# Gate and up projections of six feed-forward layers: two of three partial products in one 512-column matmul

## The edit

The two parts of the activations lie in one tile. For the nine later blocks of each feed-forward layer, the upper weights of a tile are loaded once and multiplied with both parts of the activations in one matmul of 512 columns: columns 0 to 255 of a PSUM half bank receive hi x hi, columns 256 to 511 hi x lo. The lower weights go with the upper activations, 256 columns, into columns 0 to 255. Each half of 128 hidden columns has its own PSUM half bank, so a block takes four and two blocks take all eight. VectorE adds the two halves of the columns as it reads PSUM, for the gate into `sg` and for the up projection into `hf`; silu works in place in SBUF, and the product has both factors in SBUF.

```diff
-        xT = [sbuf("xT_hi", [P, KD, S], F32R), sbuf("xT_lo", [P, KD, S], F32R)]
+        xT_both = sbuf("xT", [P, 2, KD, S], F32R)
+        xT = [xT_both[:, 0], xT_both[:, 1]]
...
+            def both_halves(u, m, bk):
+                w, (_, tiles, _) = parts(u), units[u]
+                clear(bk)
+                for t in range(tiles):
+                    take(u, t)
+                    cols = slice(m * P, (m + 1) * P)
+                    if t == 0:
+                        e.matmul(half(bk), w[0][:, t, cols], xT_both[:, :, t, :], start=True, stop=False)
+                    e.matmul(half(bk)[:, 0:S], w[1][:, t, cols], xT[0][:, t, :], start=False, stop=False)
+                    if t:
+                        mm = e.matmul(half(bk), w[0][:, t, cols], xT_both[:, :, t, :], start=False, stop=t == tiles - 1)
+                if m:
+                    mm.then_inc(*psum_full.next(("unit", u)))
...
                 for c in range(2, FT):
-                    r = c % 2
                     for k in range(2):
...
                         for m in range(2):
-                            half_F(u0 + 2 * c + k, m, xT, 0, 2 * k + r)
-                    emptied[r] = [(act_step, (st, "silu", c))]
-                    emptied[2 + r] = [(dve_step, (st, "h", c))]
+                            bk = 4 * (c % 2) + 2 * k + m
+                            both_halves(u0 + 2 * c + k, m, bk)
+                            emptied[bk] = [(dve_step, (st, "gu"[k] + " sum", c))]
...
-                    silu(c, c % 2, ("unit", u0 + 2 * c))
+                    e.wait_ge(*dve_step.at((st, "g sum", c)))
+                    silu(c, f.sg[:, c % 2, :])
...
+                def halves_sum(c, k, dst):
+                    ps = bank[2 * (c % 2) + k][:, :].rearrange("p (m h n) -> p m n h", m=2, h=2)
+                    e.wait_ge(*psum_full.at(("unit", u0 + 2 * c + k)))
+                    e.reduce_sum(dst[:, c % 2, :].rearrange("p (m n) -> p m n", n=S), ps, AX.X).then_inc(*dve_step.next((st, "gu"[k] + " sum", c)))
...
+                    halves_sum(c, 0, f.sg)
                     lo_to(u0 + 2 * c + 5)
-                    gated(c, 2 + c % 2, ("unit", u0 + 2 * c + 1))
+                    halves_sum(c, 1, f.hf)
+                    own()
+                    e.wait_ge(*act_step.at((st, "silu", c)))
+                    e.tensor_tensor(f.hf[:, c % 2, :], f.hf[:, c % 2, :], f.sg[:, c % 2, :], ALU.mult).then_inc(*dve_step.next((st, "h", c)))
```

More of the change, by code:

```diff
@@ L962, in ffn, with silu @@
                 f, u0 = at[st], first[st]
[L964 to L968, removed]
+                def silu(c, src):
+                    e.activation(f.sg[:, c % 2, :], src, ACT.Silu).then_inc(*act_step.next((st, "silu", c)))
                 hand_on(before[st], 1)
-                silu(0, 0, (st, "g", 0))
+                e.wait_ge(*psum_full.at((st, "g", 0)))
+                silu(0, half(0))
                 for k in range(4):
                     hi_to(u0 + k + 4)
-                silu(1, 2, (st, "g", 1))
+                e.wait_ge(*psum_full.at((st, "g", 1)))
+                silu(1, half(2))
                 for c in range(2, FT):
```

## The program it belongs to

```python
D_MODEL = 1024
SEQ = 256
FFN_HIDDEN = D_FF = 2816

def swiglu(x, w_gate_up, w_down):                # first four layers
    g, u = jnp.split(x @ w_gate_up, 2, axis=-1)
    return (jax.nn.silu(g) * u) @ w_down

def swiglu_2(x, w1, w3, w2):                     # last two layers
    return (jax.nn.silu(x @ w1) * (x @ w3)) @ w2
```

## Baseline

| what | value |
|---|---|
| median of 3 runs | 2002.83 us (2001.84 to 2005.62) |
| profiled execution, its time | 1997.7 us |
| its span | 1995.9 us |
| PE busy | 1921.3 us (96%), 13026 matmuls |
| PEld busy | 1739.2 us (87%), 13026 weight loads |
| DVE busy | 1140.9 us (57%) |
| ACT busy | 907.8 us (45%) |
| mean granted clock of TensorE | 0.991 |
| mean DMA rate | 173 GB/s |
| chain that ended last, PE's share | 67% (L403 36%, L420 28%) |

### One profiled run, no edit

The page is one execution under the profiler, slowest core; times in us unless marked ns, Lnnn a source line. Parts: engine busy times, 40 slices in busy tenths (PEclk is TensorE's granted clock), DMA queues, the critical chain, the costliest instruction groups (busy, mean ns, idle before and its releaser), DMA issues.

```text
span 1995.9 us, 30674 instructions
## 1 busy us (share of the span) xinstructions
PE 1921.3 (96%) x13026; PEld 1739.2 (87%) x13026; DVE 1140.9 (57%) x1701; ACT 907.8 (45%) x1410; POOL 41.0 (2%) x62
## 2 busy tenths in 40 slices
PE   8999999979999998999999999999998998999998
PEld 5879987769998887998797999899987987889996
DVE  3665446646544667554565654565556857546543
ACT  3644443623443464444364444344445545445442
POOL 0000000000000000000000000000000000000000
PEclk9999999989999999999999999999999999999999
DMA  8636555525555642655573655475547325626651
GB/s 258 222 106 211 187 177 163 177 103 174 185 185 182 218 148 95 213 179 189 171 252 106 192 188 187 132 225 176 188 152 229 121 84 196 232 87 201 190 182 72
DMA packets 245967, 346.19 MB, mean 173 GB/s; under 512 B 9198, under 2 KB 211566, under 8 KB 245831
## 3 DMA queue, kind: packets, MB, share of 16 engines
q1 hardware_dynamic: 244816, 343.52, 52.8%
q10 hardware_dynamic: 918, 0.63, 0.1%
q0 software_dynamic: 96, 0.08, 0.0%
HBM read 343.07 MB, written 1.13 MB: 172 GB/s over the span
## 4 chain that ended last, share of the span: by engine, by line
PE 67%; DVE 6%; ACT 3%; issue 1%; POOL 1%; DMA 0%; DVEq 0%; POOLq 0%; ACTq 0%
PE bank L403 36%; PE bank L420 28%; DVE w_lo L1283 3%; ACT w_hi L893 1%; PE bank L434 1%; PE bank L567 1%; ACT c_p L991 1%; PE bank L602 0%; PE bank L557 0%; PE bank L858 0%; POOL c_stats L1809 0%; PE bank L843 0%; ACT c_square L1056 0%; DMA w_raw<-w_out 0%; DVE c_p L1524 0%
## 5 line engine op out<-in xcount | busy, mean ns | idle before, releaser
L1283 DVE TENSOR_TENSOR w_lo<-w_raw,w_hi 128x1024 fp32r<-128x1024 f32 (+1 forms) x618 | 719.7, 1207 | 603.6 <-ACT w_hi L893 602.4
L893 ACT ACTIVATE w_hi<-w_raw 128x1024 fp32r<-128x1024 f32 (+1 forms) x618 | 611.1, 1040 | 565.0 <-PE bank L403 272.5
L403 PE MATMUL bank<-xT_hi,w_hi 128*128 128x256 f32 x2496 | 712.4, 285 | 2.1 <-ACT b_silu_r L1095 2.1
L403 PE MATMUL bank<-xT_lo,w_hi 128*128 128x256 f32 x2496 | 706.9, 283 | 0.0
L403 PE MATMUL bank<-xT_hi,w_lo 128*128 128x256 f32 x2496 | 706.8, 283 | 0.0
L403 PEld LDWEIGHTS bank<-xT_hi,w_hi 128*128 128x128 f32 x2496 | 479.4, 192 | 12.0 <-issue 6.6
L403 PEld LDWEIGHTS bank<-xT_lo,w_hi 128*128 128x128 f32 x2496 | 479.5, 192 | 0.2
L403 PEld LDWEIGHTS bank<-xT_hi,w_lo 128*128 128x128 f32 x2496 | 479.6, 192 | 0.0
L420 PE MATMUL bank<-w_hi,xT_hi 128*128 128x256 f32 (+2 forms) x656 | 219.7, 335 | 14.0 <-DVE w_lo L1283 7.8
L420 PE MATMUL bank<-w_lo,xT_hi 128*128 128x256 f32 (+2 forms) x656 | 216.1, 329 | 0.0
L420 PE MATMUL bank<-w_hi,xT_lo 128*128 128x256 f32 (+2 forms) x656 | 215.6, 329 | 0.0
(11 more groups left out here) (271 smaller groups left out, 1775.7 us busy)
## 6 DMA issues: line engine op xcount, KB each, us to landing
w_raw<-ffn_w_gate_up SPq DMA_DIRECT2D x88, 1024.0 KB, 5.1
w_raw<-ffn_w SPq DMA_DIRECT2D x66, 1024.0 KB, 5.3
w_raw<-ffn_w_down SPq DMA_DIRECT2D x44, 1024.0 KB, 5.0
w_raw<-a_w_qkv SPq DMA_DIRECT2D x24, 1024.0 KB, 6.1
w_raw<-w_in SPq DMA_DIRECT2D x18, 1024.0 KB, 5.2
w_raw<-b_w_in SPq DMA_DIRECT2D x12, 1024.0 KB, 5.2
w_raw<-c_w_qkv SPq DMA_DIRECT2D x12, 1024.0 KB, 5.3
w_raw<-a_w_o SPq DMA_DIRECT2D x8, 1024.0 KB, 4.9
```

What stands on the lines that cost most here:

```text
L403: mm = e.matmul(ps[:, m, :], w[wi][:, t, m * P:(m + 1) * P], x[ai][:, k0 + t, :], start=t == 0 and i == 0, stop=t == tiles - 1 and i == 2)
L893: e.activation(w_hi[u % SPLIT_SLOTS][:, sl], raw[u % RAW_SLOTS][:, sl], ACT.Copy).then_inc(*w_hi_full.next((u, k)))
L1283: e.tensor_tensor(l, raw[u % RAW_SLOTS][:, sl], h.bitcast(F32), ALU.subtract).then_inc(*w_lo_full.next((u, k)))
```

## Measured

New time over old: 0.9904, so faster.

| | before | after |
|---|---|---|
| median | 2002.94 us (4 runs, 2001.84 to 2005.62) | 1983.82 us (4 runs, 1977.80 to 1986.96) |
| ratio, 95% interval | | 0.9904 (0.9888 to 0.9919) |
| span of the profiled execution | 1995.9 us | 1984.0 us |
| matmuls | 13026 | 11298 (1728 fewer) |
| VectorE busy | 1140.9 us | 1268.4 us |

The kernel is 1.0% faster, about 19 us. The forecast was 1993 us with a range down to 1987: the direction was right, the gain twice as large as forecast.

A forecast was written before the change was run, and what follows sets the result against it. The prediction took TensorE to bound the kernel where the change acts: 288 pairs saving 0.0057 us each give 1.64 us a layer, 9.8 us over six layers, hence 1993 us, range 1987 to 2001.

The forecast's parts named there:

- TensorE bounds the kernel there, and the whole saving reaches the end: Second feed-forward layer's gate and up stretch: PE busy all 97.90 us, no new TensorE wait, all 9.8 us saved on the chain.
- The number of joined matmuls, 1728: Feed-forward layers: 9 column blocks, 2 units, 2 halves and 8 tiles give 288 pairs a layer, over six layers.
- A join saves 5.7 ns: Later feed-forward blocks: 256 + 256 columns cost 0.240 us, 512 cost 0.2343, so each joined pair saves 0.0057 us.
- the time follows the columns almost alone: Joined feed-forward matmuls: streamed columns stay the same, so removing one weight load and one matmul in three saves only 0.0057 us.
- VectorE takes the sums without holding TensorE: Feed-forward blocks: two sums of 1024 elements, 1221 ns each, raise VectorE from 6.3 to about 8.7 us per 11.5 us block.
- The gap between the two activation blocks could cost 17 ns a matmul: Rival, joined matmuls' activation reads: 1728 breaks add about 20 us, kernel 2022 us; any slower result had chance 0.11.

## Review

### Why the prediction had the right direction and half of the gain

**The main cause, shown.** The change removes one of three matmuls, with its weight load, from every group (one weight tile and 128 hidden columns), on an engine that is busy all the time, and the two that stay, with the same 768 columns in all, take 349.8 ns where the three took 360.3 ns. 1728 groups x 10.5 ns are 18.1 us of the 19 us measured. With seven of eight joined matmuls split into two of 256 columns again, and the rest of the change kept, the kernel took 2000.74 us beside 1999.81 us of the kernel before (ratio 0.9999, 0.9988 to 1.0010), and its matmuls went back to 119 to 120 ns each.

**TensorE bounds the kernel there, and the whole saving reaches the end: right.** In the second layer's gate and up blocks TensorE was busy for all 97.90 us before and all 95.10 us after, at a granted clock of 1.00. From the first matmul of a layer's last 17 weight units of gate and up to the first of its down projection, all six layers took 98.0 us before and 95.1 us after, 2.85 us less in each.

**The number of joined matmuls, 1728: right.** The profile counts 13026 matmuls before and 11298 after.

**A join saves 5.7 ns: this is the step that failed.** The prediction added two prices, each read in a stream of one width: 0.120 us for a matmul of 256 columns and 0.2343 us for one of 512, the latter from the down projection, so 354.3 ns for the new group of 512 + 256. The group measured 349.8 ns; the term was 5.7 ns and is 10.5 ns, 9.8 us where it should have been 18.1. In the changed kernel a 512 does take 234 ns from start to start, and the 256 behind it takes 116 instead of 120; with eight of 512 ahead of eight of 256 it is the 512s that are cheaper. So neither price carries over into the mixed stream, and why the group is 4.5 ns cheaper than their sum stays open. Nor was 234.3 ns the only price on hand: the trace of the kernel before has the same shape 7 ns cheaper in the opening of a mixer, where six of them pass in 358.29 - 356.93 = 1.36 us, 227 ns each (TensorE's order of time):

```profile
356.93 0.39 PE L420 MATMUL bank<-w_hi,xT_hi 128*128 128x512 f32 x1
357.15 0.39 PE L420 MATMUL bank<-w_lo,xT_hi 128*128 128x512 f32 x1
357.38 0.39 PE L420 MATMUL bank<-w_hi,xT_lo 128*128 128x512 f32 x1
357.61 0.39 PE L420 MATMUL bank<-w_hi,xT_hi 128*128 128x512 f32 x1
357.83 0.39 PE L420 MATMUL bank<-w_lo,xT_hi 128*128 128x512 f32 x1
358.06 0.39 PE L420 MATMUL bank<-w_hi,xT_lo 128*128 128x512 f32 x1
358.29 0.28 PE L403 MATMUL bank<-xT_hi,w_hi 128*128 128x256 f32 x1
```

By these rows a join would save 240 - 227 = 13 ns, 22 us in all. The two prices bracket the result: 1980 and 1993 us, and 1983.82 measured. The prediction used only the one, and its range started at 1987.

**A price per matmul: the steps move, the group's time hardly does.** After the change the 512 takes about 234 ns from start to start and the 256 behind it 116. With eight of 512 ahead of eight of 256 they take 230 and 120; the kernel took 1983.41 us. With two of 512 ahead of two of 256 it took 1981.78 us. The group takes 349.8, 349.5 and 348.6 ns in these three orders (by turns, eight and eight, two and two), so where the nanoseconds show depends on the neighbours, and the sum hardly does. As an estimate, 768 columns at one column a cycle of 2.4 GHz (the rate that a stretch at half clock shows, 213 ns for 256 columns at 1.2 GHz) are 320 ns; what is left is 40.3 ns over three matmuls and 28.6 to 29.8 ns over two, 13 to 15 ns a matmul on average. So the prediction's sentence that the time follows the columns almost alone was a wrong reading of the down projection. The Trainium skill ("TensorE: Matmul & The Clock Gate", section "Back-to-back issue gap") puts the gap of an isolated matmul at full clock at the columns over 2.4 GHz plus about 2.5 ns, by an estimate 109 and 216 ns here, and says that in a stream of weight loads and matmuls both set the spacing. This case's traces show 120 and 227 to 234 ns in such streams, so the measured rows decide.

**VectorE takes the sums without holding TensorE: right.** A sum of 1024 elements per partition took 1219 ns; the prediction took its price from another operation on 1024 elements, the lower part of a weight, at 1221. VectorE's work in the second layer's gate and up blocks rose from 51.68 to 71.71 us and stayed under TensorE's 95.10. That these sums and the new PSUM layout cost nothing that shows comes from the kernel with seven of eight joined matmuls split: it has them all, TensorE was busy for all 97.70 us there, and it takes the time of before to within 2 us.

**The gap between the two activation blocks could cost 17 ns a matmul: it did not.** The 512-column matmuls that read two blocks take 230 ns in groups of eight, less than the 234 ns of those of the down projection, which read one block.

### What to carry to other kernels

On a saturated TensorE, joining two matmuls that share their stationary operand can save a part of what a matmul takes, here 10 to 12 ns of 120, even though not one column goes; the sum on another engine was free here, where that engine had room in the same stretch (VectorE was busy for 71.71 of 95.10 us). Price a shape from every stream of it in the trace, not from the nearest one: the spread between two streams of one shape (227 and 234 ns) was larger than the saving that was taken from it. Look at the time of a whole group between two fixed points, since single start-to-start steps move with their neighbours.

### What the runs showed of the hardware that was not expected

The extra 13 ns that a 256-column matmul takes at full clock was not there at half clock. In the kernel before, a stretch at half clock has seven starts from 402.09 to 403.37 us, six steps of 213 ns, which is 256 columns at one column a cycle of 1.2 GHz with nothing on top (windows view, then TensorE's order of time):

```profile
401.60:404.20 2.60, 2.60 (x14) 2.60 (x13) 2.36 (x2) 1.08 (x2) 0.00 (x0) 0.50 0.95 372
```

```profile
402.09 0.41 PE L403 MATMUL bank<-xT_hi,w_hi 128*128 128x256 f32 x1
...
403.37 0.41 PE L403 MATMUL bank<-xT_hi,w_hi 128*128 128x256 f32 x1
```

The same section of the Trainium skill ("TensorE: Matmul & The Clock Gate", "Back-to-back issue gap") gives the columns over 1.2 GHz for an isolated matmul there, and the trace agrees.

Two things stay open. Why 512 columns take 227 ns in the mixer's opening and 234 ns in the down projection wasn't tried. The trace of the kernel before narrows it. Two mixers open with the same code (`opening`) at a granted clock of 1.00. With `xT` as the stationary operand the last 56 steps, from 345.56 us to the 358.29 shown above, take 227 ns each; with `x_memT` the 94 steps between the second pair of rows take 234 ns each (TensorE's order of time). Whether the tile, its contents or the weights streamed past it make the difference is not shown.

```profile
345.56 0.39 PE L420 MATMUL bank<-w_lo,xT_hi 128*128 128x512 f32 x1
...
358.06 0.39 PE L420 MATMUL bank<-w_hi,xT_lo 128*128 128x512 f32 x1
```

```profile
1710.21 0.40 PE L420 MATMUL bank<-w_lo,x_memT_hi 128*128 128x512 f32 x1
...
1732.24 0.39 PE L420 MATMUL bank<-w_hi,x_memT_lo 128*128 128x512 f32 x1
```

Nor was it tried what of the 13 to 15 ns belongs to the weight load and what to the matmul, since every matmul of these kernels comes with a load of its own.
